# Building the state-space tables on POOL one stage earlier, with the gate columns spread over the scan loop

**Profile.** The page is one execution under the profiler, slowest core; times in us unless marked ns, Lnnn a source line. Parts: engine busy times, 40 slices in busy tenths (PEclk is TensorE's granted clock), DMA queues, the critical chain, the costliest instruction groups (busy, mean ns, idle before and its releaser), DMA issues.

```text
span 2823.2 us, 35407 instructions
## 1 busy us (share of the span) xinstructions
PE 2254.3 (80%) x14966; PEld 1415.6 (50%) x14966; DVE 878.9 (31%) x1479; ACT 593.7 (21%) x964; POOL 63.1 (2%) x58
## 2 busy tenths in 40 slices
PE   6967776666767766776676899967999999869998
PEld 2944321222222212222221699844898799856996
DVE  5543100000000000000000454685544545573544
ACT  1411100000000000000000344201444544423443
POOL 0010000000000000000000000033000000000000
PEclk8987855665555566555655899978999999979999
DMA  5043699999999999999999754140454354232550
GB/s 231 1 167 144 268 425 425 425 425 426 425 425 425 426 425 425 425 426 426 425 426 425 311 188 162 68 164 23 162 195 183 134 188 179 86 127 90 182 184 18
DMA packets 81108, 754.27 MB, mean 267 GB/s; under 512 B 9767, under 2 KB 9928, under 8 KB 17352
## 3 DMA queue, kind: packets, MB, share of 16 engines
q1 hardware_dynamic: 78016, 748.19, 64.8%
q10 hardware_dynamic: 3016, 5.00, 0.6%
HBM read 752.11 MB, written 1.05 MB: 267 GB/s over the span
## 4 chain that ended last, share of the span: by engine, by line
PE 49%; DMA 38%; DVE 9%; ACT 1%; issue 1%; DVEq 0%; POOL 0%; POOLq 0%; ACTq 0%; SPq 0%
DMA ring<-in_w_up 19%; DMA ring<-in_w_gate 18%; PE ps L1270 18%; PE ps L1281 8%; PE ps L779 3%; PE ps L988 3%; PE ps L429 2%; PE ps L1012 2%; PE ps L1836 2%; PE ps L1704 2%; PE ps L1218 1%; PE ps L997 1%; DVE work L1632 1%; PE ps L1694 1%; PE ps L537 1%
## 5 line engine op out<-in xcount | busy, mean ns | idle before, releaser
L988 PE MATMUL ps<-ring,arena 128*32 128x352 f32 x3072 | 471.8, 764 | 175.9 <-DMA ring<-in_w_gate 92.6
L1270 PEld LDWEIGHTS ps<-hsplit,w 128*128 128x128 f32 x4224 | 517.6, 192 | 6.3
L1270 PE MATMUL ps<-hsplit,w 128*128 128x256 f32 x4224 | 520.3, 283 | 0.0
L988 PEld LDWEIGHTS ps<-ring,arena 128*32 128x32 f32 x3072 | 112.4, 154 | 525.5 <-DMA ring<-in_w_gate 188.7
L1039 DVE TENSOR_TENSOR arena<-arena,ps 128x352 f32<-128x352 f32 x32 | 15.2, 518 | 835.0 <-ACT arena L1029 835.0
L1029 ACT ACTIVATE arena<-ps 128x352 f32<-128x352 f32 x32 | 13.1, 461 | 1163.3 <-PE ps L988 1163.3
L1281 PE MATMUL ps<-w,hidsplit 128*128 128x512 f32 x1056 | 255.3, 391 | 0.0
L1341 DVE TENSOR_TENSOR w<-ring,w 128x1024 fp32r<-128x1024 f32 x176 | 214.4, 1222 | 43.8 <-ACT w L1304 43.8
L1281 PEld LDWEIGHTS ps<-w,hidsplit 128*128 128x128 f32 x1056 | 192.9, 188 | 36.6
L988 PE MATMUL ps<-work,arena 128*32 128x352 f32 x1024 | 159.4, 773 | 48.8 <-DMA work<-in_w_gate 24.4
L1304 ACT ACTIVATE w<-ring 128x1024 fp32r<-128x1024 f32 x176 | 184.1, 1051 | 0.0
(11 more groups left out here) (382 smaller groups left out, 2118.3 us busy)
## 6 DMA issues: line engine op xcount, KB each, us to landing
ring<-in_w_gate SPq DMA_DIRECT2D x96, 1408.0 KB, 35.1
ring<-in_w_up SPq DMA_DIRECT2D x96, 1408.0 KB, 35.9
ring<-in_ffn_w SPq DMA_DIRECT2D x88, 1536.0 KB, 6.4
work<-in_w_down SPq DMA_DIRECT2D x64, 1536.0 KB, 37.2
ring<-in_w_down SPq DMA_DIRECT2D x32, 1536.0 KB, 35.9
work<-in_w_up SPq DMA_DIRECT2D x32, 1408.0 KB, 32.8
work<-in_w_gate SPq DMA_DIRECT2D x32, 1408.0 KB, 32.9
ring<-in_w_down SPq DMA_DIRECT2D x32, 1024.0 KB, 35.1
```

Of the source, the lines that this page charges most:

```text
L988: last = pe.matmul(k.ps[32 * g:32 * g + CAP, 2 * w + half, 0:FH], xe[:, kk, :], slot(k, base + n)[:, g * FG + half * FH:g * FG + (half + 1 ...
L1270: last = pe.matmul(k.ps[:, 4 + c % 4, w * S:(w + 1) * S], k.w13[:, b, w, i, kk, :], k.hsplit[:, j, kk, :], start=(kk == 0 and n == 0), sto ...
```

**Timings so far.**

| | before |
|---|---|
| time, median of 3 | 2827.76 us |
| the profiled execution: its time, its span | 2824.92 us, 2823.2 us |
| PE busy, share of the span | 2254.3 us, 80% |
| DVE busy | 878.9 us, 31% |
| ACT busy | 593.7 us, 21% |
| POOL busy | 63.1 us, 2% |
| the chain that ended last, by engine | PE 49%, DMA 38%, DVE 9% |

**Computes.**

```python
def short_conv_mixer(h, gb, gc, conv_w):
    u = gc * h
    up = jnp.pad(u, ((0, 0), (CONV_WIDTH - 1, 0), (0, 0)))
    v = sum(conv_w[j] * up[:, j:j + L] for j in range(CONV_WIDTH))
    return gb * v

def s5_mixer(u, lam_re, lam_im, log_dt, b_re, b_im, c_re, c_im, d_skip, w_glu, b_glu):
    ...
    dt = jnp.exp(log_dt.astype(f32))[:, None]
    mag = jnp.exp(lr * dt)
    ab_re = mag * jnp.cos(li * dt)
    ab_im = mag * jnp.sin(li * dt)
    ...
    bu_re = jnp.einsum('blgc,gpc->blgp', ug, bb_re)
    bu_im = jnp.einsum('blgc,gpc->blgp', ug, bb_im)
    ...
    _, _, s_re, s_im = lax.associative_scan(combine, (a_re, a_im, bu_re, bu_im), axis=1)
    y = (jnp.einsum('blgp,gcp->blgc', s_re, c_re) - jnp.einsum('blgp,gcp->blgc', s_im, c_im))
    y = y.reshape(Bt, L, S5_CH) + d_skip.astype(f32) * uf
    z = jax.nn.gelu(y)
    return z * jax.nn.sigmoid(z @ w_glu + b_glu)
```

**Modification.** The state-space rates (`Rates`, small operations on ACT and DVE) move into the expert stage, ahead of its loop. The tables, and the masked blocks of the input and output matrices (`Phases`), move to POOL and into the first feed-forward layer. The tables lie in three of the ring's eight slots, so that layer and the mixer stage use a ring of five. The weights of the columns and of the gated unit are laid out anew, three columns to a slot, with the four state-space columns first. In the mixer stage PE computes those four before the loop and the other twelve inside it, two or one in each round; two of the four gates are done by DVE in the loop and two behind it. The order of the output matmuls in a round changes, and the residual and half of the output projection move ahead of the last product of the gated unit.

```diff
+S5_ORDER = [12, 13, 14, 15] + [_c for _j in range(4) for _c in (_j, 8 + _j, 4 + _j)]
+NARROW = 5
+S5_SLOTS = 6
...
-def ffn(k, u, base):
+def ffn(k, u, base, slots=SLOTS, beside=None):
...
-    TURNS = FC // SLOTS
+    UNROLL = slots if slots % 2 == 0 else 2 * slots
+    TURNS = FC // UNROLL
...
+        if beside:
+            beside.scalar(act)
...
-    return Stage(tensor, scalar, vector)
+    return Stage(tensor, scalar, vector, beside and beside.gpsimd)
...
+class Phases:
...
+    def gpsimd(self, pool):
...
+        step(pool.memset(cosT[:, :, 0:1], 1.0))
+        step(pool.memset(sinT[:, :, 0:1], 0.0))
+        step(pool.tensor_copy(sm(12), sm(5)))
+        step(pool.tensor_copy(sm(13), sm(4)))
+        n = 1
+        while n < S:
+            pr, pi = (sm(i).unsqueeze(2).to_broadcast([P, 16, n]) for i in (12, 13))
+            rows = min(16, 512 // n)
+            for h in range(0, 16, rows):
+                hh = slice(h, h + rows)
+                a1, a2 = (a[:, 0:rows * n].rearrange("p (i t) -> p i t", t=n) for a in (m1, m2))
+                step(pool.tensor_tensor(a1, cosT[:, hh, 0:n], pr[:, hh], ALU.mult))
+                step(pool.tensor_tensor(a2, sinT[:, hh, 0:n], pi[:, hh], ALU.mult))
+                step(pool.tensor_tensor(cosT[:, hh, n:2 * n], a1, a2, ALU.subtract))
+                step(pool.tensor_tensor(a1, cosT[:, hh, 0:n], pi[:, hh], ALU.mult))
+                step(pool.tensor_tensor(a2, sinT[:, hh, 0:n], pr[:, hh], ALU.mult))
+                step(pool.tensor_tensor(sinT[:, hh, n:2 * n], a1, a2, ALU.add))
+            n *= 2
...
-def conv_s5(k, base, s5_params):
+def conv_s5(k, base):
...
+        def outputs(j):
+            pe.wait_ge(q["s_put"], 2 * (j + 1))
+            pe.wait_ge(q["s_put_dve"], 2 * (j + 1))
+            for at, (n, part) in enumerate(((0, 1), (0, 3), (1, 0), (1, 2))):
+                for i in range(2):
+                    tile = 2 * j + i
+                    r = 32 * (tile % 4)
+                    last = pe.matmul(y_bank(tile // 4, slice(r, r + 32)), cT[:, n, tile // 4, r:r + 32],
+                                     prods[j % 3][:, part, i, :], start=(at == 0), stop=(at == 3))
+            last.then_inc(q["y_done"], 1)
...
+        column(0)
+        for n in range(4):
+            for j in range(4):
+                last = pe.transpose(k.ps[:, n, j * P:(j + 1) * P], blocks[:, n, j * P:(j + 1) * P], k.ident)
+            last.then_inc(q["bc_turned"], 1)
+        column(1)
+        pe.wait_ge(q["bc_put"], 4)
+        pe.wait_ge(q["copied"], B["copied"] + 1)
+        states(0)
+        states(1)
+        column(2)
+        column(3)
+        pe.wait_ge(q["copied"], B["copied"] + 4)
+        at = 4
+        for j in range(8):
+            for _ in range(2 if j % 2 == 0 else 1):
+                column(at)
+                at += 1
+            if j < 6:
+                pe.wait_ge(q["v_parts"], 4 * (j + 1))
+                states(j + 2)
+            outputs(j)
+        pe.wait_ge(q["v_parts"], 4 * 8)
+        residual(k, pe, fix(k, "seed1"))
...
+        pe.wait_ge(q["ya_put"], 2)
+        for kk in range(2):
+            for t in range(ST):
+                for half in range(2):
+                    out_part(t, half, kk)
+        pe.wait_ge(q["z_put"], 4)
...
+            last.then_inc(q["glu_done"], 1)
+        pe.drain().then_inc(k.slot_freed, 1)
+        pe.wait_ge(q["ya_put"], 4)
+        for kk in range(2, 4):
...
         turn_back(0)
         for j in range(8):
             if j < 7:
                 turn_back(j + 1)
             scan(j)
+            if j == 4:
+                gate(0)
+            if j == 6:
+                gate(1)
...
+        gate(2)
+        gate(3)
...
-    n = add_ffn(0, 0, base)
+    n = add_ffn(0, 0, base, slots=NARROW, beside=Phases(k, t["s5_params"]))
```

More of the change, by code:

```diff
@@ L58 @@
 WIDE_USES = 3 * DK * NE
+FIRST_NARROW = FIRST_WIDE + WIDE_USES
+NARROW = 5
+S5_SLOTS = 6
 ARENA = 16256
+NARROW_USES = FF // P + S5_SLOTS + 3
 WORK = 12288
@@ L66 @@
                ("inv_freq", 24), ("attn_g", DK), ("conv_w", 36), ("conv_b", 12), ("skip", 8), ("hy_g", HC),
-               ("subln_g", 1), ("ffn_g", DK), ("filt", 3), ("conv_w2", 12), ("s5_d", 4), ("b_glu", 4), ("ln_g", 6 * DK), ("ln_b", 6 * DK), ("misc", 40)]:
+               ("subln_g", 1), ("ffn_g", DK), ("filt", 3), ("conv_w2", 12), ("s5_d", 4), ("b_glu", 4), ("ln_g", 6 * DK), ("ln_b", 6 * DK), ("misc", 40), ("rates", 48), ("small", 256)]:
     FIX[_n] = (_at, _w)
@@ L114, in slot_of @@
             return (n - FIRST_WIDE + FIRST_WIDE % SLOTS) % WIDE
+        if FIRST_NARROW <= n < FIRST_NARROW + NARROW_USES:
+            return (n - FIRST_NARROW) % NARROW
         return n % SLOTS
@@ L123, in landing, with hold @@
         return self.mark[n]
+    def hold(self, slots, n):
+        for s in slots:
+            self.last[s] = n
 class Core:
@@ L1034, in vector @@
         dve.sem_inc(y_put, 1)
+        rates.vector(dve)
         with dve.Fori(0, NE // NG) as four:
@@ L1275, in down @@
             b = c % 2
-            pe.wait_ge(w2_split, e * SLOTS + (before + c + 1))
-            pe.wait_ge(hidden_split, e * SLOTS + (before + c + 1))
+            pe.wait_ge(w2_split, e * UNROLL + (before + c + 1))
+            pe.wait_ge(hidden_split, e * UNROLL + (before + c + 1))
             for t in range(ST):
@@ L1289, in tensor @@
         with pe.Fori(0, TURNS) as e:
-            for c in range(SLOTS):
+            for c in range(UNROLL):
                 pair(c + 1, e)
                 down(c, e)
-        for c in range(TURNS * SLOTS, FC):
+        for c in range(TURNS * UNROLL, FC):
             if c + 1 < FC:
@@ L1307, in down_high @@
             if c:
[L1308 removed]
+                act.wait_ge(k.slot_freed, e * UNROLL + (base + c - 1))
             act.activation(k.w2[:, c % 2, 0], slot(k, base + c)[:, 2 * D:3 * D], ACT.Copy).then_inc(w2_high, 1)
         def chunk(c, e=0):
[L1312 to L1313 removed]
+            act.wait_ge(pair_done, e * UNROLL + (before + c + 1))
+            act.activation(silu[:, c % 2, :], k.ps[:, 4 + c % UNROLL % 4, 0:S], ACT.Silu).then_inc(silu_put, 1)
             if c + 2 < FC:
                 pair_high(c + 2, 0, e)
[L1316 removed]
+            act.wait_ge(hidden_put, e * UNROLL + (before + c + 1))
             act.activation(k.hidsplit[:, c % 2, 0], hidden[:, c % 2, :], ACT.Copy).then_inc(hidden_high, 1)
@@ L1344, in down_low @@
         def down_low(c, e=0):
-            dve.wait_ge(w2_high, e * SLOTS + (before + c + 1))
+            dve.wait_ge(w2_high, e * UNROLL + (before + c + 1))
             dve.tensor_tensor(k.w2[:, c % 2, 1], slot(k, base + c)[:, 2 * D:3 * D], k.w2[:, c % 2, 0].bitcast(F32),
@@ L1349, in chunk @@
         def chunk(c, e=0):
-            dve.wait_ge(silu_put, e * SLOTS + (before + c + 1))
-            dve.tensor_tensor(hidden[:, c % 2, :], silu[:, c % 2, :], k.ps[:, 4 + c % 4, S:2 * S],
+            dve.wait_ge(silu_put, e * UNROLL + (before + c + 1))
+            dve.tensor_tensor(hidden[:, c % 2, :], silu[:, c % 2, :], k.ps[:, 4 + c % UNROLL % 4, S:2 * S],
                               ALU.mult).then_inc(hidden_put, 1)
@@ L1354, in chunk @@
                 pair_low(c + 2, 0, e)
-            dve.wait_ge(hidden_high, e * SLOTS + (before + c + 1))
+            dve.wait_ge(hidden_high, e * UNROLL + (before + c + 1))
             dve.tensor_tensor(k.hidsplit[:, c % 2, 1], hidden[:, c % 2, :], k.hidsplit[:, c % 2, 0].bitcast(F32),
@@ L1373, in vector, with s5_small @@
         with dve.Fori(0, TURNS) as e:
-            for c in range(SLOTS):
+            for c in range(UNROLL):
                 chunk(c, e)
-        for c in range(TURNS * SLOTS, FC):
+        for c in range(TURNS * UNROLL, FC):
             chunk(c)
         norm.vector(dve)
-    return Stage(tensor, scalar, vector)
-def conv_s5(k, base, s5_params):
+    return Stage(tensor, scalar, vector, beside and beside.gpsimd)
+def s5_small(k):
+    small = fix(k, "small").rearrange("p (n i) -> p n i", n=16)
+    return lambda i: small[:, i, :]
@@ new lines, with __init__, scalar, vector @@
+class Rates:
+    def __init__(self, k, s5_rates):
+        self.k, self.s5_rates, self.sm = k, s5_rates, s5_small(k)
+        self.lr, self.li, self.dt = (fix(k, "rates")[:, 16 * i:16 * i + 16] for i in range(3))
+        self.loaded, self.exp1, self.exp_arg, self.mag_put = (k.sem(f"s5_{s}") for s in ("rates_loaded", "exp1", "exp_arg", "mag_put"))
+        self.sin_arg, self.sin_done = k.sem("sin_arg"), k.sem("sin_done")
+    def scalar(self, act):
+        sm = self.sm
+        act.dma_start(fix(self.k, "rates"), self.s5_rates).then_inc(self.loaded, 16)
+        act.wait_ge(self.loaded, 16)
+        act.activation(self.dt, self.dt, ACT.Exp).then_inc(self.exp1, 1)
+        act.wait_ge(self.exp_arg, 1)
+        act.activation(sm(2), sm(2), ACT.Exp).then_inc(self.mag_put, 1)
+        act.wait_ge(self.sin_arg, 3)
+        act.activation(sm(4), sm(4), ACT.Sin).then_inc(self.sin_done, 1)
```

(205 more changed lines are left out.)

109 lines of the change are left out of this document (24 added, 85 removed).

**Effect.** New time over old: 0.9841, so faster.

The kernel after takes 2782.7 us (median of 4 runs, 2781.71 to 2786.15), against 2828.07 us for the kernel before on the same chip: a ratio of 0.9841 with a 95% interval of 0.9827 to 0.9856, or 45.4 us less. The forecast was 2776 us, 52 us less. The spans of the two profiled executions differ by 2823.2 - 2780.0 = 43.2 us.

A forecast was written before the change was run, and what follows sets the result against it. In the state-space stage DVE was taken to bound the first 78 us and almost wholly the 71.7 us loop, PE the 47.5 us tail. Head, loop and tail: -65 + 15 - 2 = -52 us, so 2776 us, range 2760 to 2796.

The forecast's parts named there:

- The head: State-space stage before its loop: two columns, transposes and first states remain, 13 us for 78, a gain of 65.
- POOL hides the tables in the layer ahead: Feed-forward layer before the stage: POOL builds the tables in 120 us, hidden within 199.5 us bound by PE.
- The strongest way to the other side: Layer before: over a microsecond overhead per short POOL operation, tables about 260 us, layer 60 us late, 2836 us; slower 0.05.
- The tail: Stage after the loop: PE's work is kept, residual and projection parts are placed around the gated unit; gains 2 to 4 us.
- The loop pays back 15 us: Stage's loop: with twelve columns on PE and two gates it should take 87 us, 15 longer.
- the size of one turn: Loop: POOL's products, outputs, two columns, states and DVE's work make 21 us per two rounds, against 17 to 18 before.
- busier matmuls hold the clock: Loop: busier matmuls were expected to hold the clock higher than the 0.69 granted in a loop measured before.
- the forecast's 87: Loop: predicted length of 87 us, including 14 us of columns before the second states and two gates of 2.4 us.
- the gates were put into the sum at 2.4 us each: Loop: two gates done by DVE were counted at 2.4 us each within the 87 us.
- priced the outputs at the 2.81 us: Loop: outputs taken at 2.81 us; the other measured form was 5.33, in a loop granted 0.69 of the clock.

**Why the prediction was nearly right, and what it undersized.**

The main cause of the 45 us: the stage's first 76 us, in which DVE built tables and PE computed sixteen columns side by side, shrank to 12 us. With the tables moved to POOL and all sixteen columns still ahead of the loop the kernel took 2817.2 us, only 10 us under the 2826.8 us of the kernel before, since the columns alone hold the head at 63 us. Spreading twelve of them over the loop brought the rest: 2782.7 us. Spreading the columns while the tables stay on DVE was not run; that it would not have been enough either is argued from DVE's 57.7 us of work in those 76 us.

Point by point:

- **The head, up to DVE's first product in the loop, gains 65 us.** It gained 63.8: 76.0 to 12.2 us. The sum of two columns, transposes and first states was right.
- **POOL hides the tables in the layer ahead, in some 120 us.** They took 128 us, in a layer that took 201.1 us against 201.2 without them, with 64 us to spare. The strongest way to the other side, over a microsecond of overhead in each short operation, did not come: of the 41 products and sums of 128x16, 33 took 0.2 to 0.3 us on POOL and eight 1.1 to 1.3.
- **The tail, behind the loop's last output matmul, gains 2 to 4 us.** It gained 1.9: 46.5 to 44.6 us.
- **The loop pays back 15 us.** This term was too small: it paid 19.9, 72.7 to 92.6 us. The mechanism was as described, one or two columns ahead of the states that DVE waits for; with the states put first in each round the loop took 77.6 us and the kernel 2766.9 us, while a loop with no column in it took 77.6 us too. So 15 of the 20 us go with that order; the other 5 stay without it, in a loop that DVE bounds with two gates in it. What failed is the size of one turn, put at 21 us for two rounds and measured at 23.8. The forecast let busier matmuls hold the clock, and on the whole they did (0.91 in the loop, against 0.69 before); but ahead of every second round's outputs, three times in all, PE still stood idle for 4.1 us until POOL's products came, and the granted clock was 0.50 behind that. Twice, outputs and columns then took 3.63 and 8.24 us or a little more, instead of 1.92 and 7.1 (the third time 3.21 and 7.1). With eight spare matmuls in that wait in three of the rounds, they fell to 1.9 and 7.2 us, the turn to 21.0 us, the loop to 86.8 us, near the forecast's 87, and the kernel to 2774.8 us. That nearness is in part luck, as two further terms were off: outputs at the full clock took 1.9 us, not 2.8, and the gates were put into the sum at 2.4 us each. A gate in the loop took 4.2 us beside POOL's products (2.3 behind the loop, where POOL was idle), but the first of the two cost nothing: DVE still waited 3.3 us for states behind it.

So the sum was -64 + 20 - 2 = -46 us in place of -65 + 15 - 2 = -52, and the step that was off is the assumption that the loop's outputs and columns would run at the full clock throughout. It had priced the outputs at the 2.81 us of the kernel before and not at its 5.33 us. The Trainium skill, TensorE: Matmul & The Clock Gate, section Part 1: The HAM clock gate, says that the clock has two levels, 1.2 and 2.4 GHz, set by how busy the engine has lately been. The traces agree: 0.50 behind an idle stretch of 4 us, 1.00 with that stretch filled.

**What to carry to other kernels.**

When work is moved off the engine that bounds a stage, look at what ran beside it: here the matmuls beside the tables were nearly as long, and moving the tables with all columns left ahead of the loop brought 10 us of 45. When work is then spread into a loop as filler, its place in the in-order queue decides its price: ahead of what the other engine waits for it cost 15 us, behind that it cost nothing (77.6 us with the twelve columns in the loop and without them). And a wait in a loop may cost more than its own length, since the matmuls behind it can start at half the clock; price them at the durations that rows show behind such a wait.

**What the runs showed of the hardware.**

POOL's table work made DVE slower, in a layer where nobody had to wait for it. These rows are DVE's splitting of weights and its gating in that layer, the kernel before and then the kernel after (count, then busy us and mean ns):

```profile
L1341 DVE TENSOR_TENSOR w<-ring,w 128x1024 fp32r<-128x1024 f32 x44 | 53.6, 1222 | 11.0 <-ACT w L1304 11.0
...
L1351 DVE TENSOR_TENSOR arena<-arena,ps 128x256 f32<-128x256 f32 x22 | 9.3, 421 | 77.9 <-ACT arena L1313 77.9
```

```profile
L1357 DVE TENSOR_TENSOR w<-ring,w 128x1024 fp32r<-128x1024 f32 x44 | 67.9, 1547 | 10.9 <-ACT w L1318 10.9
...
L1367 DVE TENSOR_TENSOR arena<-arena,ps 128x256 f32<-128x256 f32 x22 | 9.2, 420 | 46.1 <-ACT arena L1327 45.8
```

The subtraction with both inputs in SBUF went from 1222 to 1547 ns on the mean of a layer in which POOL was at work for 118 us; the product that reads one input from PSUM stayed at 420. Cut at POOL's last row (1724.4 us), the layer of the kernel after shows that the ring of five is not the reason; the first row is up to there, the second from there on:

```profile
L1357 DVE TENSOR_TENSOR w<-ring,w 128x1024 fp32r<-128x1024 f32 x32 | 53.2, 1669 | 7.7 <-ACT w L1318 7.7
...
L1357 DVE TENSOR_TENSOR w<-ring,w 128x1024 fp32r<-128x1024 f32 x12 | 14.7, 1222 | 3.2 <-ACT w L1318 3.2
```

The Trainium skill, SBUF — State Buffer, section Who interferes with whom, says that a DVE instruction with two SBUF inputs contends with a POOL instruction that reads SBUF, that one with at most one does not, and that copies and scalar operations contend if they run in a two-port mode. The trace agrees with the first two in these rows. POOL paid as well: its products and sums of 128x512 took 1.0 to 1.4 us or 1.9 to 2.2 us, and on POOL's and DVE's timelines every long one lies beside a DVE subtraction with two SBUF inputs, though not every one that lies beside such a subtraction is long. DVE's busy time in the layer rose from 103.9 to 135.3 us; it stayed hidden because PE was busy for 196.6 of the 201 us. In the loop the first two operations of a gate show the same beside POOL (kernel after; in the kernel before, without POOL, they took 426 and 353 ns). The second has one tensor input, so it would go with the third of those statements of the Trainium skill; whether it ran in a two-port mode no row shows.

```profile
L1682 DVE TENSOR_TENSOR work<-work 128x256 f32<-128x256 f32 x1 | 1.5, 1485 | 0.0
L1683 DVE TENSOR_SCALAR arena<-work,arena 128x256 f32<-128x256 f32 x1 | 1.2, 1241 | 0.0
```

DVE's scans pay too. Four of them took 4.5 to 4.7 us beside POOL's sums and products, in the last round of the kernel before (4.52 us) as in the other rounds of both kernels, and 2.43 us in the last round of the kernel after, where the second gate had let POOL finish first. By these numbers POOL's work beside the scans costs DVE some 2 us in each of seven rounds, about 14 us of a loop that DVE bounds (an estimate; no run moved it).
